# Norm roots between sub-layers of a two-layer decoder step taken from token sums of o*o, x*go and go*go

### Which function is being tuned?

```python
def rmsnorm(x, g):
    y = xf * lax.rsqrt(jnp.mean(xf * xf, axis=-1, keepdims=True) + EPS)
    return y * g
def modulated_norm(x, c, w_mod, b_mod, g):
    shift, scale, gate = jnp.split(c @ w_mod + b_mod, 3, axis=-1)
    return rmsnorm(x, g) * (1 + scale) + shift, gate
for l in range(DEPTH):                                   # DEPTH = 2, D_MODEL = 1024
    h, gate = modulated_norm(x, c, mod_w[l, 0], mod_b[l, 0], norm_g[l, 0])
    o = short_conv_mixer(h, ...) if l == 0 else nsa_mixer(h, shared_kv(x, ...), ...)
    x = x + gate * rmsnorm(o, norm_g[l, 1])
    h, gate = modulated_norm(x, c, mod_w[l, 1], mod_b[l, 1], norm_g[l, 2])
    o = conv_ffn(h, ...)     # silu(conv(h @ w_up) second half) * first half, then @ w_down
    x = x + gate * rmsnorm(o, norm_g[l, 3])
```

### Which lines change?

With go = gate * o, the mean square of the new x is that of x plus 2 r1 sum(x*go) plus r1 r1 sum(go*go), where r1 is the reciprocal root of o. While the units of the sub-layer's output run, ScalarE now squares o, scales it by the gate in place and squares that; GpSimd gates the 8 sample tokens, multiplies x by go and adds up go*go; VectorE adds up o*o and x*go. After the last unit TensorE sums each of the three over the partitions into 128x5 (tokens on the partitions); both roots and reciprocals are taken on 128x5, and spread to all partitions by small products. VectorE then runs one row per tile: o times r1, x plus that, x times r2; GpSimd makes the low part of h instead of VectorE. The modulation parts are computed in the order 2, 0, 3, 1, so that tiles 0 to 3 of h need two of them; the parts with q + 2 and q + 3 come after the first tile, and their transposes after further tiles. In the first turn of the next sub-layer both units run at each k. The last update has its root on 128x5 too. Some semaphores are merged, and the loads of cached value rows wait for those of the keys.

```diff
@@ -41,10 +41,10 @@
 
 
 MODS = ([(0, c, z) for c, z in zip((2, 0, 3, 1, 4, 5), ("z2", "z0", "z1", "o0", "z0", "z1"))]
-        + [(1, c, z) for c, z in enumerate(("h0", "h1", "z0", "z1", "z0", "z1"))]
-        + [(4, c, z) for c, z in enumerate(("h0", "h1", "z0", "z1"))]
+        + [(1, c, z) for c, z in zip((2, 0, 3, 1, 4, 5), ("h0", "h1", "z0", "z1", "z0", "z1"))]
...
-        + [(3, c, z) for c, z in enumerate(("z0", "z1", "h0", "h1", "z0", "z1"))])
...
@@ -152,6 +152,10 @@
         epst = keep("epst", 128, 1)
         ss = keep("ss", 128, 5)
         rt = keep("rt", 128, 5)
+        r1 = keep("r1", 128, 5)
+        rr = keep("rr", 128, 5)
+        sw = keep("sw", 128, 5)
+        rs2s = keep("rs2s", 128, NS)
...
-            def spread(r):
+            def spread(r, prompt, sample, first=False):
 
...
+                return mm(sample, r[0:NS, 4:5].to_broadcast([NS, 128]), ident[0:NS, 0:NS], start=True, stop=True)
 
             def line_groups():
...
+            def sums(out, acc):
+
+                for i in range(4):
+                    mm(out[:, i:i + 1], acc[:, 128 * i:128 * i + 128], ones[:, 0:1], start=True, stop=True)
+                mm(out[:, 4:5], acc[:, NT - 128:NT], ones[:, 0:1], start=True, stop=True).then_inc(S["sum_done"], 1)
...
-            def mod_boundary(q, m, extra=(lambda: None,) * 3):
-
-                mod_product(q, range(4))
-                norm_sum(m)
-                mod_product(q, range(4, KT))
-                mod_product(q + 1)
-                extra[0]()
+            def mod_boundary(q, b, first=lambda: None):
+
+                mod_product(q)
+                pe.wait_ge(S["sq_added"], 8 * b + 8)
+                sums(sum_o, sq)
+                first()
+                mod_product(q + 1, range(4))
+                pe.wait_ge(S["x_added"], 8 * b + 8)
+                sums(sum_x, xg)
                 mod_transpose(q)
+                pe.wait_ge(S["g_added"], 8 * b + 8)
+                sums(sum_g, gq)
+                mod_product(q + 1, range(4, KT))
+                if b < 2:
+                    pe.wait_ge(S["s_taken"], b + 1)
+                pe.wait_ge(S["rs_ready"], 2 * b + 2)
+                spread(r1, r1p, rs1).then_inc(S["norm_done"], 1)
+                pe.wait_ge(S["rs_ready"], 2 * b + 3)
+                spread(rt, r2p, rs2).then_inc(S["norm_done"], 1)
                 mod_transpose(q + 1)
+                pe.wait_ge(S["t_ready"], 8 * (1, 2, 4)[b] + 1)
                 mod_product(q + 2)
-                norm_tiles(m + 1, range(2))
+                mod_product(q + 3)
                 mod_transpose(q + 2)
-                extra[1]()
-                norm_tiles(m + 1, range(2, KT))
-                mod_product(q + 3)
                 mod_transpose(q + 3)
-                extra[2]()
 
             pe.wait_ge(S["tr_taken_a"], 5)
             pe.wait_ge(S["tr_taken_v"], 5)
             pe.wait_ge(S["rs_ready"], 1)
...
 
             def phase(name, hi, lo, waits=(), extra=None, between=None):
                 def body(i, first):
-                    for u in range(2):
-                        unit(name, i, u, hi, lo, waits=waits if first and u == 0 else (),
-                             between=between if first and u == 0 else None)
+                    if first and between is not None:
+                        for k in range(KT):
+                            between(k)
+                            for u in range(2):
+                                unit(name, 0, u, hi, lo, waits=waits, tiles=range(k, k + 1))
+                    else:
+                        for u in range(2):
+                            unit(name, i, u, hi, lo, waits=waits if first and u == 0 else ())
...
                 gates = MOD_AT[2 * l + 1] + 4
-                pe.wait_ge(S["rs_ready"], 4 * l + 3)
                 pe.wait_ge(S["s_taken"], 1 + l)
                 def gate_products(k):
-                    if k in (1, 4):
-                        mod_product(gates + k // 4)
+                    if k in (4, 7):
+                        pe.wait_ge(S["mod_kept"], gates)
+                        mod_product(gates + k // 7)
 
                 def gate_transposes():
...
-            def squares(m, waits, between={}):
-
-                for k in range(KT):
-                    for name, value in waits(k):
-                        act.wait_ge(S[name], value)
-                    fn(o[:, k, :], x[:, k, :], ACT.Square).then_inc(S["sq_ready"], 1)
-                    if k in between:
-                        rows(between[k], between[k] + 1)
-
-            def root(m):
-
-                act.wait_ge(S["norm_done"], m + 1)
-                fn(rstd[:, :], pn[:, PSO:PSO + NT], ACT.Sqrt, scale=1.0 / D, bias=epst[:, 0:1]).then_inc(S["rms_ready"], 1)
-
-            def affine(q, scale, shift, gates=None, tiles=range(KT)):
+            def root(out, src, n):
+
+                fn(out[:, :], src, ACT.Sqrt, scale=1.0 / D, bias=epst[:, 0:1]).then_inc(S["rms_ready"], 1)
+
...
-                        if m is not None:
-                            if not (first and m == 1):
-                                act.wait_ge(S["sq_added"], 8 * m + k - 9)
+                        if b is not None:
+                            ok = o[:, bass.ds(k, 1), :].rearrange("p a n -> p (a n)")
+                            if not first:
+                                act.wait_ge(S["sq_added"], 8 * b + k - 1)
                             hold(act, S["out_taken"], n + 1)
-                            fn(sqt[s][:, :], o[:, bass.ds(k, 1), :].rearrange("p a n -> p (a n)"), ACT.Square)\
-                                .then_inc(S["sq_ready"], 1)
-                    if last_turn and m is not None and name in NEXT:
-                        for s in range(2):
-                            split_hi(NEXT[name], 0, s)
+                            fn(sqt[s][:, :], ok, ACT.Square).then_inc(S["sq_ready"], 1)
+                            if first and s == 0:
+                                act.wait_ge(S["gate_set"], b + 1)
+                            hold(act, S["sq_ready"], 8 * b + k + 1)
+                            fn(ok[:, 0:NP], ok[:, 0:NP], ACT.Copy, scale=gate[:, bass.ds(k, 1), 0:1].rearrange("p a n -> p (a n)"))\
+                                .then_inc(S["go_ready"], 1)
+                            if b < 3:
+                                if not first:
+                                    act.wait_ge(S["g_added"], 8 * b + k - 1)
+                                act.wait_ge(S["go_ready"], 8 * b + k + 1)
+                                hold(act, S["gs_ready"], 8 * b + k + 1)
+                                fn(gqt[s][:, :], ok, ACT.Square).then_inc(S["gq_ready"], 1)
+                        if last_turn and s == 0 and b is not None and name in NEXT:
+                            split_hi(NEXT[name], 0, 0)
                 body(0, True)
                 with act.Fori(1, 3) as i:
...
                 body(FH - 1, False, last_turn=True)
 
+            def boundary(b, q, m, name, after=lambda: None):
+
+                sh, s_, _ = site((1, 4, 3)[b])
+                rows(m, m + 1)
+                act.wait_ge(S["sum_done"], 3 * b + 2)
+                root(r1, sum_o, b)
+                after()
+                act.wait_ge(S["s2_ready"], b + 1)
+                root(rt, ss[:, :], b)
+                rows(m + 1, m + 2)
+                split_hi(name, 0, 1)
+                affine(q, s_, sh, range(2), gqt)
+                rows(m + 2, m + 3)
+                affine(q, s_, sh, range(2, 4), gqt)
+                rows(m + 3, m + 4)
+                affine(q, s_, sh, range(4, KT), gqt)
+
             def ffn(l, q):
...
-            def update(p, gate, kept={}):
-
-                ch.link(v.tensor_tensor(ts[:, :, :], o[:, :, NP:NT], rs_s, ALU.mult))
-                ch.link(v.tensor_tensor(ts[:, :, :], ts[:, :, :], gate[:, :, 1:NC9], ALU.mult))
+            rs1_s, rs2_s, rs3_s = (r.unsqueeze(1).to_broadcast([128, KT, NS]) for r in (rs1, rs2s[:, :], pu[1][:, 0:NS]))
+
+            def last_update():
+
+                dve.wait_ge(S["rms_ready"], 8)
+                v.reciprocal(r1[:, :], r1[:, :]).then_inc(S["rs_ready"], 1)
+                dve.wait_ge(S["norm_done"], 8)
+                dve.wait_ge(S["gs_ready"], 32)
+                dve.wait_ge(S["go_ready"], 32)
+                ch.link(v.tensor_tensor(ts[:, :, :], o[:, :, NP:NT], rs3_s, ALU.mult))
                 v.tensor_tensor(x[:, :, NP:NT], x[:, :, NP:NT], ts[:, :, :], ALU.add).then_inc(S["x_updated"], 1)
                 for k in range(KT):
-                    ch.link(v.tensor_tensor(nt[k % 2][:, 0:NP], o[:, k, 0:NP], rstd[:, 0:NP], ALU.mult))
-                    v.scalar_tensor_tensor(x[:, k, 0:NP], nt[k % 2][:, 0:NP], gate[:, k, 0:1], x[:, k, 0:NP], ALU.mult, ALU.add)\
-                     .then_inc(S["x_updated"], 1)
-                    if k in kept:
-                        mods(kept[k], kept[k] + 1)
-                dve.wait_ge(S["x_updated"], 9 * (p + 1))
```

(195 more changed lines are left out.)

179 lines of the change are left out of this document (81 added, 98 removed).

### What did one profiled run look like?

How to read it: one execution, slowest core, us unless ns; L and a number is a source line. 1 busy time by engine, 2 the same in 40 slices (tenths; PEclk the granted TensorE clock), 3 DMA queues, 4 the chain that set the end, 5 groups by cost and what they waited for, 6 DMA issues and landing times. The chain is left out here.

```text
span 1600.2 us, 32427 instructions
## 1 busy us (share of the span) xinstructions
PE 1506.7 (94%) x12210; PEld 1361.2 (85%) x12210; DVE 787.5 (49%) x1465; ACT 607.5 (38%) x1068; POOL 274.7 (17%) x272
## 2 busy tenths in 40 slices
PE   6999997999999999999879998988989999999996
PEld 3899994999999999789659755555959999999995
DVE  3444427566326663442141377665176662266624
ACT  4332335433323332342342366643353332233422
POOL 0011121111001112200012355521301110011120
PEclk7899999999999999989988899998999999999998
DMA  9533256233323334613963214632652333233321
GB/s 333 165 93 92 83 193 238 69 89 97 109 71 92 92 106 133 230 36 107 227 177 67 86 36 142 202 114 71 214 203 79 92 102 103 72 92 92 111 73 59
DMA packets 270455, 193.80 MB, mean 121 GB/s; under 512 B 32811, under 2 KB 236827, under 8 KB 270229
## 3 DMA queue, kind: packets, MB, share of 16 engines
q1 hardware_dynamic: 267357, 184.23, 38.2%
q10 hardware_dynamic: 3016, 8.48, 1.5%
HBM read 186.80 MB, written 10.45 MB: 123 GB/s over the span
## 5 line engine op out<-in xcount | busy, mean ns | idle before, releaser
L818 PE MATMUL pu<-h_hi,w_hi 128*128 128x260 f32 x2240 | 457.6, 286 | 14.5 <-DVE h_lo L1744 10.5
L818 PE MATMUL pu<-h_hi,w_lo 128*128 128x260 f32 x2240 | 454.8, 285 | 0.0
L818 PE MATMUL pu<-h_lo,w_hi 128*128 128x260 f32 x2240 | 454.7, 285 | 0.0
L818 PEld LDWEIGHTS pu<-h_hi,w_hi 128*128 128x128 f32 x2240 | 349.1, 191 | 20.2 <-issue 9.9
L818 PEld LDWEIGHTS pu<-h_hi,w_lo 128*128 128x128 f32 x2240 | 349.2, 191 | 0.0
L818 PEld LDWEIGHTS pu<-h_lo,w_hi 128*128 128x128 f32 x2240 | 348.6, 191 | 0.0
L1770 DVE TENSOR_TENSOR w_lo<-w_raw,w_hi 128x1024 fp32r<-128x1024 f32 (+1 forms) x164 | 215.8, 1316 | 247.2 <-ACT w_hi L1194 215.0
L1194 ACT ACTIVATE w_hi<-w_raw 128x1024 fp32r<-128x1024 f32 (+1 forms) x158 | 176.0, 1117 | 66.0 <-PE pu L818 62.3
L818 PE MATMUL pu<-act_hi,w_hi 128*128 128x260 f32 x832 | 167.9, 283 | 0.1
L818 PE MATMUL pu<-act_hi,w_lo 128*128 128x260 f32 x832 | 167.8, 283 | 0.0
L818 PE MATMUL pu<-act_lo,w_hi 128*128 128x260 f32 x832 | 167.3, 282 | 0.0
(11 more groups left out here) (327 smaller groups left out, 1619.7 us busy)
## 6 DMA issues: line engine op xcount, KB each, us to landing
w_raw<-in_ffn_w_up SPq DMA_DIRECT2D x88, 512.0 KB, 3.7
mw_z<-in_mod_w SPq DMA_DIRECT2D x13, 2048.0 KB, 12.8
w_raw<-in_ffn_w_down SPq DMA_DIRECT2D x32, 704.0 KB, 4.5
w_raw<-in_a_w_in SPq DMA_DIRECT2D x24, 512.0 KB, 3.8
mw_w<-in_mod_w SPq DMA_DIRECT2D x6, 2048.0 KB, 12.4
mw_h<-in_mod_w SPq DMA_DIRECT2D x4, 2048.0 KB, 10.9
w_raw<-in_w_kv SPq DMA_DIRECT2D x12, 512.0 KB, 3.6
w_raw<-in_a_w_out SPq DMA_DIRECT2D x8, 512.0 KB, 3.5
```

Source lines behind the costliest of these rows:

```text
L818: last = mm(pu[slot][:, PSO + HALF * c:PSO + HALF * (c + 1)], w[:, k, :], h[:, k, HALF * c:HALF * (c + 1)], start=(k == 0 and w is w_hi[s] ...
```

### What were the times without the change?

| | |
|---|---|
| time, median of 3 | 1601.73 us (1596.57 to 1602.2) |
| time of the profiled execution | 1602.06 us |
| its span | 1600.2 us |
| TensorE (PE) busy | 1506.7 us, 94% |
| VectorE (DVE) busy | 787.5 us, 49% |
| ScalarE (ACT) busy | 607.5 us, 38% |
| GpSimd (POOL) busy | 274.7 us, 17% |
| mean granted TensorE clock | 0.969 |

### What was expected?

At each boundary TensorE was taken to wait for a serial chain of the other engines. Shortening it by 8 + 8 + 5 us, plus 2 us at the end, less some 4 us semaphore latency, gave 1584 us, range 1571 to 1600.

### Faster or slower?

Change in run time: +1.1%.

The changed kernel takes 1616.59 us (median of 4 runs, 1614.65 to 1621.27) against 1600.31 us for the kernel before beside it: ratio 1.0109, 95% interval 1.0078 to 1.014. It is slower by 16 to 17 us, where a gain of 17 to 18 us was forecast. The profiled execution, the slowest of the four, took 1621.27 us with a span of 1619.5 us (before: 1600.2 us). Busy times rose on every engine: PE 1519.4 us, DVE 818.1 us, ACT 629.1 us, POOL 332.4 us; the mean granted TensorE clock fell from 0.969 to 0.952.

The account below looks back on a forecast made before the run.

Parts of the forecast that it names:

- The sum: Path from the last output unit to the first pair's end at each boundary, forecast to gain 17 to 18 us overall.
- the first spread: At a boundary, behind the last output unit: passes, modulation products, token sums and roots, estimated at 10 to 11 us.
- 8 + 8 + 5 + 2 us less 4 us: Forecast gains at three boundaries and 2 us at the end, less some 4 us for semaphore latency.
- the 4 us for semaphores: Deduction of some 4 us for semaphore latency, taken off the forecast gains.
- the pair of units: First pair behind a boundary: forecast to end at 41 us at two boundaries, 44 at the third, against 49.
- the last low part of h: GpSimd's final low part at a boundary, forecast near 40 us, at about 1.2 us a tile.
- The end: End of the kernel: a gain of 2 us forecast from the smaller reciprocal.
- 44 us at the third boundary: Pair's end where h overlaps a modulation weight, against 41 us at the other two; a 5 us gain.
- The strongest case for slower: At boundaries, ScalarE rows alternating with in-order transposes and lower TensorE clock end each pair at 52 us: 1610 us; slower 0.09.

### Why was the prediction wrong?

**The main cause.** The kernel became slower, 1616.59 us against 1600.31 us, mostly at the boundary ahead of the last gated MLP, which lost 16.0 us in the trace. Some 9.8 us of them came from one wait in ScalarE's program order. The change put the split of the next sub-layer's first weight (into its high and low part) in front of the eviction of the last output unit, and a third 2 MB modulation load in front of that weight's own load. ScalarE waited 5.80 us for the weight, the eviction came 4.0 us late, TensorE paused for 4.7 us, and then ran 19 us at the lower level of its clock (granted clock 0.50, products of 3.65 us instead of 1.95 us). With the load alone moved back the kernel took 1609.68 us (ratio 1.0063 instead of 1.0109), with the eviction alone put first 1609.72 us (1.0068); in both that boundary lost 6.2 us. By these ratios the wait cost 6.6 to 7.4 us; the two traces show more, and the one of the changed kernel is of its slowest run. The Trainium skill, PSUM — Partial Sum Buffer, section "Engine vs sequencer instructions", says that "ScalarE/VectorE/GpSimdE queues are strict FIFO"; the trace agrees, with the unit ended at 1159.1 us and its eviction at 1163.24 us, right behind the split. The Trainium skill, TensorE: Matmul & The Clock Gate, part 1, section "What's actually happening", gives the two levels as 1.2 and 2.4 GHz; the product's 3.65 against 1.95 us, 1.9 times, is close to that.

**The step that failed there.** The sum began with three ScalarE passes over o "behind the last unit" and put the first spread 10 to 11 us after it. It put the wait in front of the eviction at nothing, and the clock at full. From the eviction to the first spread the changed kernel took 16.3 us, and the eviction itself was 4.0 us late; with the load moved back the same stretch took 10.2 us, as forecast.

**The rest of the loss.** The h of the sample tokens lies over a modulation weight at that boundary, and VectorE waited 5.01 us for the weight's product; with the load moved back and the samples made two tiles later the kernel took 1605.45 us (1.003). At the key/value boundary, 4.8 us lost, the position-bias products moved out of time in which TensorE waited into the first pair of units, 6.9 us of work that the sum did not name; with most of them left out as well the kernel took 1600.71 us (1.0008). Together the three steps come to the whole loss, the last of them as a price only, since that kernel does less work than the one before. What they leave is a change that gains nothing, not 17 us. (The sum's own terms, 8 + 8 + 5 + 2 us less 4 us, make 19 us; no run measures the 4 us for semaphores.)

**Why there was no gain of 8 us at an undisturbed boundary.** The prediction had the pair of units end 41 us after the last output unit instead of 49. At the first boundary, where none of the three causes acts, it ended after 46.2 us (before: 49.3 us). The part of the sum for the other engines was right: the last low part of h was forecast near 40 us and was done at 279.7 us, 40.9 us after the eviction at 238.80 us. The step that failed is what came behind it: the sum let the pair end 1 us later, as if TensorE were waiting for that tile, and it took 5.3 us. From 268 to 285 us TensorE was busy all the time, at a granted clock of 0.89:

```profile
268.00:285.00 17.00, 17.00 (x129) 14.04 (x128) 8.21 (x15) 8.01 (x13) 5.30 (x5) 0.89 0.40 127
```

Behind the last low part came the rest of the tile before (1.0 us), the second of two modulation products for the gate that the sum does not name (1.9 us), the last tile itself (1.5 us), and ScalarE's eviction of the first unit with a split of the next weight, which stood in front of the second unit's eviction (0.9 us):

```profile
277.15 2.53 POOL L2267 TENSOR_TENSOR h_lo<-hf,h_hi 128x512 fp32r<-128x512 f32 x2 [0.78 <-ACT h_hi L1243]
...
283.54 0.60 ACT L1378 ACTIVATE ub<-pu 128x520 f32<-128x520 f32 x1 [0.28 <-PE pu L825]
284.04 1.05 ACT L1217 ACTIVATE w_hi<-w_raw 128x1024 fp32r<-128x1024 f32 x1
```

At the last boundary the same stretch took 4.9 us in the changed kernel, and 5.1 us with the load moved back and the samples made later. Besides, from 247 to 268 us TensorE had 0.72 to 0.80 of its clock, where the kernel before had 1.00; the sum priced all its work at full clock.

**The term that was missing.** Of the 3.1 us by which the pair ended earlier, 2.7 us were lost at the unit behind it, which took 10.4 us instead of 7.7 us: it started 1.2 us later behind the pair, since both weight buffers were in use until the pair ended, and ran 1.5 us longer, at a granted clock of 0.61 from 288 to 291 us. The prediction stopped its sum at the pair. With the first turn run unit by unit this boundary stayed within 0.9 us. The whole kernel took 1628.11 us (1.0196), so the pairing is not what made it slower; at the key/value boundary it was worth 6.4 us in the trace.

**What was right.** The extra squares, scalings and sums fit under the output units: the spacing of the attention output's units is unchanged within 0.01 us a unit up to the held one. The reciprocal fell from 3.40 to 0.19 us. The end gained 0.5 us where 2 us were forecast, since three narrow steps (sums 1.3 us, root and reciprocal, spread 2.3 us) took the reciprocal's place. "44 us at the third boundary" named the overlap of h and weight rightly, at 3 us; undone in part, it gave 3.5 us in the trace. The strongest case for slower, given a chance of 0.09, named TensorE's pauses and its lower clock, and with these it had half of the mechanism; the pause that cost most came from the weight that the eviction stood behind, and not from the rows and transposes that it named. That its 1610 us came nearest to the measured time is in part luck.

**What stays open.** Matmuls added at the boundaries to keep TensorE occupied did not keep its clock at 1.00 (0.59 from 247 to 254 us) and made the kernel 1631.02 us (1.0205). So neither the cause of the fall at the first boundary nor its price is shown.

### What carries over to other kernels?

When work moves between engines at a stage boundary, write each engine's new program order down and ask at every wait what stands behind it: here a wait for a load that nobody needed yet stood in front of the eviction that TensorE did need, and a pause of 4.7 us cost nearly 10 in the trace, some 7 in the timed runs. Carry the sum past the first result to the next steady unit, since buffers held longer in the first turn are paid for in the second. Small products that were free in a wait are free only as long as that wait is there; when it is shortened, find them a new one.

### What did the runs show of the hardware?

A pause of 4.7 us on TensorE was followed by 19 us at granted clock 0.50 although TensorE was busy in all of them, with products of 512 columns, sums of one column and transposes. With the eviction put first the pause was 0.78 us, and the granted clock over the same time (1164 to 1183 us) 0.71 and then 0.75: it still fell, but later. The kernel before has such a pause too, 4.8 us in front of its first unit at 1186.0 us, with a granted clock of 0.52 from 1183 to 1190 us, so its 49 us were not all at full clock either. In the changed kernel the clock also fell at the first boundary with TensorE busy for 7.54 of the 8 us ahead of it (239 to 247 us); a busy engine in the page is not yet one at full clock.
